# Two more expert matrices outside the ring in the second round, and a shorter way to the first group's places in a decoder trunk

## What was changed

The second round's downs 8 and 9 go to the annex places of the first round's pieces 7 and 10 once those are used, and no longer through the ring. The second and third rounds are written out ahead of the loop. The logits of each token chunk have a bank of their own, and VectorE works on chunk 0 as soon as it is complete. The members of the first group (the eight experts of rounds 0 and 1) are found by comparing each pair of its logits; the rest of the router (the argmaxes over all groups), the places of all experts and the counts move into the first round's body, between the gather and the later quarters. The fillers are 8 for 16 in the router and 3 for 6 ahead of the gather. The diff, without its smallest hunks (the names of the banks, the definition of `in_front`):

```diff
@@ -55,7 +55,9 @@
 GLA_PIECES, FOX_PIECES = 9, 12
 ANNEX = (6, 7, 10, 11)
 
-RING_FILLS = ROUNDS * PIECES - len(ANNEX)
+SECOND = (8, 9)
+
+RING_FILLS = ROUNDS * PIECES - len(ANNEX) - len(SECOND)
 
 FOX_BASE = GLA_PIECES + RING_FILLS
 MOE_BASE = [GLA_PIECES, FOX_BASE + FOX_PIECES]
@@ -204,7 +206,7 @@
 
 
 
-WAKE = {"start": 6, "router": 16, "down": 8, "gather": 6}
+WAKE = {"start": 6, "router": 8, "down": 8, "gather": 3}
 
 
 PAIRED = (4, 5, 7, 4)
@@ -436,8 +439,8 @@
             b = bank(p + key)[:, 0:2 * P]
             return b if by_tokens(p) else b.rearrange("p (u t) -> p u t", u=2)
 
-        def in_annex(k):
-            return sum(a < k for a in ANNEX)
+        def in_annex(k, places=ANNEX):
+            return sum(a < k for a in places)
 
         class Round:
 
@@ -447,7 +450,7 @@
             def __init__(self, it, off, split=False, last=False):
                 self.it, self.off, self.split = it, off, split
                 self.last = last
-                self.first = isinstance(it, int) and 2 * it + off == 0
+                self.first, self.second = (isinstance(it, int) and 2 * it + off == n for n in range(2))
 
             def times(self, per, n=0):
 
@@ -488,10 +491,14 @@
 
                 if rd.first and k in ANNEX and not self.overflow:
                     n = ANNEX.index(k)
-                    return annex[n], annex_landed[n], 16 * (self.layer + 1)
+                    return annex[n], annex_landed[n], 16 * ((self.layer if n == 0 else 2 * self.layer) + 1)
+                if rd.second and k in SECOND and not self.overflow:
+                    n = 1 + SECOND.index(k)
+                    return annex[n], annex_landed[n], 16 * (2 * self.layer + 2)
                 fill = PIECES * rd.off + k
                 if not self.overflow:
                     fill += self.base - (in_annex(k) if rd.first else len(ANNEX))
+                    fill -= 0 if rd.first else in_annex(k, SECOND) if rd.second else len(SECOND)
                 if self.overflow:
                     return ring[:, fill % RING, :], self.landed[fill % RING], 16 * (3 * rd.it + fill // RING + 1)
                 return ring[:, fill % RING, :], self.landed[fill % RING], 16 * (3 * rd.it + laps(fill))
@@ -505,9 +512,11 @@
                             body(Round(it, u))
                     return
                 body(Round(0, 0, split=True))
-                with eng.Fori(0, self.n_rounds // UNROLL - 1) as it:
+                body(Round(0, 1))
+                body(Round(0, 2))
+                with eng.Fori(0, self.n_rounds // UNROLL - 2) as it:
                     for u in range(UNROLL):
-                        body(Round(it, 1 + u))
+                        body(Round(it, 3 + u))
 
             def last_round(self):
                 return Round(self.n_rounds // UNROLL - 1, 1, last=True)
@@ -630,17 +639,22 @@
                             await_left(ph, rd, k - RING)
                         expert_piece(ph, rd, k)
 
-                second = Round(0, 1)
+                second, third = Round(0, 1), Round(0, 2)
+                for k in range(PIECES):
+                    if k < RING + len(SECOND):
+                        await_left(ph, first, (0, 1, 2, 3, 4, 5, 8, 9, 7, 10)[k])
+                    else:
+                        await_left(ph, second, k - RING - len(SECOND))
+                    expert_piece(ph, second, k)
                 for k in range(PIECES):
                     if k < RING:
-                        await_left(ph, first, (0, 1, 2, 3, 4, 5, 8, 9)[k])
+                        await_left(ph, second, (2, 3, 4, 5, 6, 7, 10, 11)[k])
                     else:
-                        await_left(ph, second, k - RING)
-                    expert_piece(ph, second, k)
+                        await_left(ph, third, k - RING)
+                    expert_piece(ph, third, k)
                 with sp.Fori(0, ROUNDS // UNROLL - 2) as it:
                     for u in range(UNROLL):
-                        whole(Round(it, 2 + u))
-                whole(Round(ROUNDS // UNROLL - 1, 0))
+                        whole(Round(it, 3 + u))
                 overflow(l)
                 whole(ph.last_round())
 
@@ -742,7 +759,7 @@
 
             def tables(l):
 
-                await_evacuated(pool, f"m{l}_pos")
+                await_evacuated(pool, f"m{l}_cnt")
                 pool.wait_ge(main[l].wsel_ready, l * ROUNDS + 1 + START)
                 pool.wait_ge(main[l].up_full, l * ROUNDS + 1 + START)
                 more, start, end, tmp = (ovr[:, i, :] for i in range(4))
@@ -798,7 +815,7 @@
 
             tables(0)
             pool.wait_ge(sem("tables_ready"), 1)
-            pool.wait_ge(main[0].up_full, 1 + START)
+            pool.wait_ge(main[0].y_full, 4 + START)
 
             step(g.memset(k_f[FD:P], 0.0))
             step(g.memset(q_f[FD:P], 0.0))
@@ -1053,33 +1070,40 @@
             last_out_part("g", GLA_AT["y0"], oT_g, 0)
 
             def router(l):
-                b = fill(f"m{l}_log")
                 pe.wait_ge(sem("wr_in"), 8 * 16)
 
                 def logits(t, chunks):
                     for c in chunks:
                         if c in (0, 4):
                             await_evacuated(pe, f"m{l}_xT{t}{c // 4}")
-                        mm = pe.matmul(b[:, t * P:t * P + GROUPS + NE], xT[:, c, t * P:(t + 1) * P], wr[:, l, c, :],
+                        mm = pe.matmul(bank(f"m{l}_log{t}")[:, 0:GROUPS + NE], xT[:, c, t * P:(t + 1) * P], wr[:, l, c, :],
                                        start=(c == 0), stop=(c == DC - 1))
                     return mm
 
 
-                fill(f"m{l}_pos")
+                fill(f"m{l}_log0")
                 logits(0, range(0, 4))
                 turn_h("gf"[l], l, 1)
-                logits(0, range(4, DC))
-                full(logits(1, range(DC)), f"m{l}_log")
+                full(logits(0, range(4, DC)), f"m{l}_log0")
+                fill(f"m{l}_log1")
+                full(logits(1, range(DC)), f"m{l}_log1")
                 b = fill(f"m{l}_pos")
                 stay_awake(b, WAKE["router"])
-                pe.wait_ge(sem("member"), l + 1)
+                pe.wait_ge(sem("member"), 2 * l + 1)
+                pe.matmul(b[:, 0:2 * PER], upto[:, 0:P], member[:, :, 0:PER], start=True, stop=False)
+                full(pe.matmul(b[:, PER:2 * PER], upto[:, P:2 * P], member[:, 0, 0:PER], start=False, stop=True),
+                     f"m{l}_pos")
+                stay_awake(PS[:, 6, :], WAKE["gather"])
+
+            def all_places(l):
 
                 both = member[:].rearrange("p t e -> p (t e)")
                 ones = upto[:, P:2 * P]
+                b = fill(f"m{l}_cnt")
+                pe.wait_ge(sem("member"), 2 * l + 2)
                 pe.matmul(b[:, 0:2 * NE], upto[:, 0:P], both, start=True, stop=False)
                 pe.matmul(b[:, NE:2 * NE], ones, member[:, 0, :], start=False, stop=True)
-                full(pe.matmul(b[:, 2 * NE:4 * NE], ones, both, start=True, stop=True), f"m{l}_pos")
-                stay_awake(bank(("g_y10", "f_y10")[l]), WAKE["gather"])
+                full(pe.matmul(b[:, 2 * NE:4 * NE], ones, both, start=True, stop=True), f"m{l}_cnt")
 
             def rounds(ph):
                 def quarter(j):
@@ -1197,13 +1221,16 @@
                         if rd.split and c == 3:
                             pe.wait_ge(ph.hid_ready, r)
                             split_gate_and_up(rd, r, range(0, 2))
+                    if rd.split:
+                        all_places(ph.layer)
+                        split_gate_and_up(rd, r, range(2, 6))
                     pe.wait_ge(ph.wsel_ready, ph.number(rd, 1))
                     for t in range(TC):
                         mm = pe.transpose(PS[:, 6, t * P:(t + 1) * P], wsel[:, t, :], ident[:])
                     mm.then_inc(ph.wsel_turned, 1)
                     pe.wait_ge(ph.hid_ready, r)
                     if rd.split:
-                        split_gate_and_up(rd, r, range(2, 8))
+                        split_gate_and_up(rd, r, range(6, 8))
                     else:
                         whole_gate_or_up(rd, r, 0)
                         if meets_fox:
@@ -1890,32 +1917,51 @@
                                               op0=ALU.subtract, op1=ALU.is_equal)
 
             def router(l):
-                await_full(dve, f"m{l}_log")
                 dve.wait_ge(sem("wr_in"), 8 * 16)
-                logs = bank(f"m{l}_log")[:, 0:TC * P].rearrange("p (t n) -> p t n", t=TC)
                 flat = lf[:].rearrange("p (t g) j -> p t (g j)", t=TC)
+                top_g, group_first = best_g[:, 0, :], best_g[:, 2, :]
+
+                first = lf[:].rearrange("p (t g) j -> p t g j", t=TC)[:, :, 0, :]
+                same, above = (wsel[:, i, :].rearrange("p (t j i) -> p t j i", t=TC, j=PER) for i in range(TC))
+                pairs = [P, PER, PER]
+                for t in range(TC):
```

(77 more changed lines are left out.)

## What the kernel has to compute

```python
def hier_moe(x, w_coarse, b_coarse, w_fine, b_fine, w_gate, w_up, w_down):   # 4 groups x 8 experts
    xt = x.reshape(b_ * s_, d)
    p_coarse = softmax(xt @ w_coarse + b_coarse)
    pc_top, g_idx = lax.top_k(p_coarse, 1)                     # one group per token
    lf = (xt @ w_fine + b_fine).reshape(-1, 4, 8)
    lf_sel = jnp.take_along_axis(lf, g_idx[:, :, None], axis=1)[:, 0]
    pf_top, j_idx = lax.top_k(softmax(lf_sel), 2)              # two experts in that group
    gate = pc_top * pf_top / sum(pf_top)
    e_idx = g_idx * 8 + j_idx
    # each expert: y = (silu(x @ w_gate[e]) * (x @ w_up[e])) @ w_down[e]
    y = grouped_experts(xt, e_idx, gate, w_gate, w_up, w_down)
    return y

for layer in range(2):
    h = h + mixer(rmsnorm(h), ...)
    h = h + hier_moe(rmsnorm(h), ...)                          # w_gate, w_up (32, 1024, 512), w_down (32, 512, 1024), f32
return rmsnorm(h, final_norm)
```

## The kernel as it stood

| what | before |
|---|---|
| median of 3 runs | 1189.27 us (1189.04 to 1190.85) |
| the profiled execution | 1191.45 us |
| its span | 1189.7 us, 14238 instructions |
| busy: TensorE (PE) | 858.1 us (72%) |
| busy: VectorE (DVE) | 312.5 us (26%) |
| busy: ScalarE (ACT) | 159.5 us (13%) |
| busy: GpSimd (POOL) | 81.4 us (7%) |
| memory read | 442.60 MB, 373 GB/s over the span |
| chain that ended last | DMA 49%, PE 45%, SPq 2%, DVE 2% |

### One profiled run, no edit

How to read it: one execution, slowest core, us unless ns; L and a number is a source line. 1 busy time by engine, 2 the same in 40 slices (tenths; PEclk the granted TensorE clock), 3 DMA queues, 4 the chain that set the end, 5 groups by cost and what they waited for, 6 DMA issues and landing times.

```text
span 1189.7 us, 14238 instructions
## 1 busy us (share of the span) xinstructions
PE 858.1 (72%) x5829; PEld 473.4 (40%) x5829; DVE 312.5 (26%) x714; ACT 159.5 (13%) x348; POOL 81.4 (7%) x145
## 2 busy tenths in 40 slices
PE   8999986747374738377999999994565646565666
PEld 7886633313131303133799965531222121222132
DVE  6784421101010101020576672320101011010122
ACT  2353210000000000000311262100000000000002
POOL 2000049000000000000000000180000000000000
PEclk9999998878787878779999999997877888787879
DMA  9965999999999999999974465899999999999995
GB/s 330 293 240 227 381 416 377 429 426 429 429 427 429 429 430 428 427 427 409 387 268 145 182 267 212 356 381 428 429 429 426 431 426 430 429 427 430 427 419 232
DMA packets 64006, 444.40 MB, mean 374 GB/s; under 512 B 11785, under 2 KB 11793, under 8 KB 42194
## 3 DMA queue, kind: packets, MB, share of 16 engines
q1 hardware_dynamic: 63442, 443.67, 90.7%
q10 hardware_dynamic: 512, 0.02, 0.0%
HBM read 442.60 MB, written 1.05 MB: 373 GB/s over the span
## 4 chain that ended last, share of the span: by engine, by line
DMA 49%; PE 45%; SPq 2%; DVE 2%; issue 1%; ACT 1%; DVEq 0%
DMA ring<-in_expert_w_up_dram 17%; DMA ring<-in_expert_w_down_dram 15%; DMA ring<-in_expert_w_gate_dram 15%; PE ps L1125 10%; PE ps L1165 7%; PE ps L903 7%; PE ps L899 6%; PE ps L915 5%; PE ps L1110 2%; SPq L596 2%; DMA ring<-in_gla_w_in_dram 1%; PE ps L859 1%; PE ps L835 1%; PE ps L1094 1%; PE ps L1063 1%
## 5 line engine op out<-in xcount | busy, mean ns | idle before, releaser
L1125 PE MATMUL ps<-ring,xT 128*32 128x512 f32 x1792 | 224.3, 658 | 145.7 <-DMA ring<-in_expert_w_up_dram 135.1
L1165 PE MATMUL ps<-ring,xT 128*32 128x512 f32 x960 | 140.3, 713 | 118.3 <-DMA ring<-in_expert_w_down_dram 115.6
L1125 PEld LDWEIGHTS ps<-ring,xT 128*32 128x32 f32 x1792 | 61.4, 120 | 298.2 <-issue 236.8
L1165 PEld LDWEIGHTS ps<-ring,xT 128*32 128x32 f32 x960 | 35.6, 128 | 207.8 <-issue 150.3
L2036 DVE TENSOR_TENSOR xT<-xT,ps 128x512 f32<-128x512 f32 x16 | 11.0, 688 | 382.8 <-PE ps L1125 362.1
L2056 DVE TENSOR_TENSOR xn<-xn,ps 128x512 f32<-128x512 f32 x52 | 35.8, 688 | 270.2 <-PE ps L1183 270.2
L1094 PE MATMUL ps<-area,h 128*128 128x128 f32 x512 | 69.3, 299 | 32.4 <-DVE area L2005 23.1
L1094 PEld LDWEIGHTS ps<-area,h 128*128 128x128 f32 x512 | 66.1, 212 | 45.9 <-issue 45.9
L1183 PE MATMUL ps<-xT,rstd_bc 128*128 128x512 f32 x128 | 59.6, 606 | 0.7 <-ACT xT L1468 0.7
L903 PE MATMUL ps<-ring 128*128 128x128 f32 x448 | 54.4, 279 | 0.4 <-DVE ring L1646 0.4
L903 PEld LDWEIGHTS ps<-ring 128*128 128x128 f32 x448 | 53.2, 195 | 1.0 <-issue 0.6
(11 more groups left out here) (279 smaller groups left out, 907.7 us busy)
## 6 DMA issues: line engine op xcount, KB each, us to landing
ring<-in_expert_w_gate_dram SPq DMA_DIRECT2D x62, 2048.0 KB, 19.7
ring<-in_expert_w_up_dram SPq DMA_DIRECT2D x62, 2048.0 KB, 19.7
ring<-in_expert_w_down_dram SPq DMA_DIRECT2D x58, 2048.0 KB, 21.6
ring<-in_gla_w_in_dram SPq DMA_DIRECT2D x5, 2048.0 KB, 14.8
ring<-in_kv_w_dram SPq DMA_DIRECT2D x4, 2048.0 KB, 19.9
ring<-in_fox_w_in_dram SPq DMA_DIRECT2D x4, 2048.0 KB, 20.3
ring<-in_gla_w_out_dram SPq DMA_DIRECT2D x2, 2048.0 KB, 11.3
area<-in_expert_w_gate_dram SPq DMA_DIRECT2D x2, 2048.0 KB, 10.9
```

Of the source, the lines that this page charges most:

```text
L1125: mm = pe.matmul(PS[quarter(j), a, :], xgT[:, c, quarter(j)], ws[j][:, c, :], start=(c == 0), stop=(c == DC - 1))
L1165: mm = pe.matmul(PS[quarter(j), 2 + half, :], hidT[:, f, quarter(j)], w, start=(f == 0), stop=(f == FC - 1))
```

## Measured

Run time went down by 0.58%.

| what | before | after |
|---|---|---|
| median of 4 runs | 1189.25 us (1189.04 to 1190.85) | 1182.55 us (1180.76 to 1184.68) |
| ratio | | 0.9942, 95% interval 0.9923 to 0.996 |
| the profiled execution, its span | 1191.45 us, 1189.7 us | 1184.68 us, 1182.9 us |

What follows compares the result with a forecast made beforehand. The stream of expert weights was taken to bound the kernel; 1189.3 us less 5.0 for the second rests and 3.8 for the first gave 1180.5 us, range 1177.5 to 1184.0.

Steps and rivals of the forecast that it cites:

- The sum: Whole kernel: 1189.3 us less 5.0 for the second rests and 3.8 for the first rests gives 1180.5 us.
- the second rest vanishes: DMA rest near 185-205 and 780-800 us: downs 8 and 9, sent early, cover it; gain 2.4 and 2.6 us.
- the router's chain frees the first quarter 1.9 us earlier per layer: First rest of each layer: VectorE ranks chunk 0 while chunk 1 is multiplied; gain 1.9 us per layer, 3.8 together.
- the rest of the router fits beside the first quarters: First round: deferred router work, 3.3 us on VectorE, fits beside two quarters whose releases give the queue 9.8 us of work.
- the feared slow case: First rest: half the fillers drop the clock, deferred router delays quarter 2; 5 us more per layer, 1194 us; slower: 0.03.
- one recovered there is gained at the end: First rounds: each microsecond of DMA rest recovered shortens the whole kernel by a microsecond; 5.0 and 3.8 us counted in full.

## Looking back

### Why the forecast held, and where its terms were wrong

The direction was right, and 1182.55 us lies in the range of 1177.5 to 1184.0. The sum, 1180.5, came within 2.1 us partly by luck: it counted 8.8 us of rest recovered where 11.3 were, and it let all of that reach the end, where 4.6 us did not.

The main cause of the outcome is that the DMA engines, which set the pace of both expert stretches at 426 to 431 GB/s, rest less in each layer's first two rounds: 15.2 us in four rests became 3.9 us. The first rest of a layer ends when TensorE has used the first quarter of the first round's gates and ups, the second when it has used the second round's gates. Two kernels, each with one half of the change and both with the rounds written out (whose price alone no run shows), show which part acts on which rest. With the two more downs outside the ring and the router as before, the kernel is 3.5 us faster (ratio to the kernel before 0.997, interval 0.9957 to 0.9983), and the DMA share from 185 to 205 us goes from 0.88 to 1.00. With the router's change and all of the second round's downs through the ring, the share from 145 to 155 us goes from 0.69 to 0.95, but the time hardly moves (0.9989, 0.9978 to 1.0). Both together give 0.9942 (0.9923 to 0.996).

- That the second rest vanishes, because two pieces of 2 MB last longer than it: right, in both layers. The forecast said 5.0 us for the two; counted in windows of 1 us they shrank by 5.9.
- That the router's chain frees the first quarter 1.9 us earlier per layer: right in kind, too small. It was 2.6 us in the first layer (145.59 for 148.21) and 2.6 in the second (4.2 of lead where 1.65 had been). In the first layer the member was written 2.3 us earlier (139.63 for 141.92), as 1.7 us remained of VectorE's 3.9 behind the first step on the last chunk (2.2 were forecast), and the way from there to the gather was 0.3 us shorter. The two first rests shrank by 5.4 us, for 3.8 in the forecast.
- That the rest of the router fits beside the first quarters: only nearly. Its products stand on TensorE's path, and from the first gather to the first product with the downs it is 21.46 us for 20.56, in both layers alike. Of the 2.6 us, 1.7 are left at the second round's gate. With the two downs outside the ring the DMA engines have work past that gate, and the 0.9 us cause no rest; with the router's change alone the first layer's second rest grew from 3.4 to 4.0 us.
- The fillers stood in the forecast only as a danger to the clock. They were a term of the sum: with 16 and 6 back, the product with the member starts 1.75 us after it could in both layers, and the ratio is 0.9963 (0.9949 to 0.9977; the interval overlaps the changed kernel's). Before the change they ended at 141.57 us, just ahead of the member at 141.92; once the member comes at 139.6 they are in the way. With half of them the granted clock stays at 1.00 from 135 to 155 us, so the feared slow case had no ground in this stretch.
- The step that failed is "one recovered there is gained at the end". Set the rests that each kernel lost (in one profiled execution each) beside the time that it gained, as the interval of its ratio gives it: the two downs alone 6.0 us of rest and 2.0 to 5.1 us of time, the router alone 5.8 and 0 to 2.6, the changed kernel 11.3 and 4.8 to 9.2, the same with 16 and 6 fillers 8.4 and 2.7 to 6.1. The time is less each time.
- One place where it goes is the product with the up matrices of a layer's last round. TensorE waits for their landing (3.7 to 9.4 us in these kernels and the one before), then begins at the lower of its two clock levels. The product takes 8.65 and 9.11 us in the two layers before the change and 9.72 and 9.41 after, so 1.1 and 0.3 us count against the change. With fillers in that wait it took 7.07 us in both layers, and the ratio went to 0.992 (0.9903 to 0.9936; it overlaps the changed kernel's). Most of what these fillers win the kernel before loses as well, so they do not show where the other 3.2 us of the 4.6 went.
- How much is lost differs from execution to execution. In the profiled one of the changed kernel the stream led by 5.3 us when the first layer's last ups were issued, and the second layer began only 1.65 us early. Of the 3.7 us lost, 0.9 went until the ups had landed (29.25 us for 28.34; no run tells why), 1.1 in their product and 1.6 in the forget gates (5.27 us for 3.72, mean granted clock from 578 to 588 us 0.66 for 0.85). The last 1.6 us are no steady cost of the change: the gates took 3.72 us in each half of it alone and with the 16 and 6 fillers back, and 4.14 with the fillers ahead of the ups. With the 16 and 6 fillers back nothing at all was lost at this place (a lead of 3.7 us at the issue, 3.9 where the second layer begins). What makes the clock fall at the forget gates, where TensorE had rested only 0.5 us, stays open, and so does how the loss divides in an execution near the median.

The Trainium skill, TensorE: Matmul & The Clock Gate, section "HAM oscillation — how this bites in real kernels", says that waits for a DMA between short bursts of matmuls put the array back to its lower clock each time, so that each burst starts cold. This case's trace agrees for the up products: TensorE waited 5.0 us for the last ups and then ran at 0.50, and without the idle wait it ran at 1.00. At the forget gates the trace shows a fall with no such wait ahead of it.

Also the Trainium skill, DMA: Bandwidth & Descriptors, section "Where 436 GB/s comes from", puts the ceiling of the ports into the on-chip memory at 435 GB/s. The trace agrees as far as it goes: from 185 to 205 and from 780 to 800 us, at an engines' share of 1.01, the changed kernel shows 427 and 428 GB/s. So a stretch like that is shortened by resting less or by moving fewer bytes.

### What to carry to other kernels

Where a stream of loads sets the pace, list the stretches in which it rests, find for each the release that ends it, and price a change by them. Work that is deferred from ahead of the first release to behind it can delay the second, unless the stream has places of its own to go on with. When a chain that fillers cover gets shorter, shorten the fillers with it. And carry the gain through to the end: ask at each handover from the stream to compute what clock the engine will have.

### What the runs showed of the hardware beyond that

Steps on VectorE that do not wait for each other start closer together than the ones that do. In the changed kernel's timeline two comparisons of 64 elements per partition start 0.13 us apart (136.99 and 137.12) though each takes 0.22 us, while in the kernel before two steps of the same size, of which the second waits for the first, start 0.25 us apart and take 0.22 us each:

```profile
136.99 0.22 DVE L1937 TENSOR_TENSOR area<-lf 128x64 f32<-128x64 f32 x1
137.12 0.22 DVE L1938 TENSOR_TENSOR area<-lf 128x64 f32<-128x64 f32 x1
```

```profile
139.90 0.22 DVE L1936 SCALAR_TENSOR_TENSOR rest<-hot_a,lf 128x64 f32<-128x64 f32 x1
140.15 0.22 DVE L1873 TENSOR_REDUCE best_f<-rest 128x8 f32<-128x64 f32 x1
```

And the same work on TensorE can take two lengths from one execution, and one layer, to the next. The second round's gather of 32 products took 5.46 or 5.47 us in eight of the twelve layers profiled here and 3.84 us in four, with the same wait of 2.4 to 2.5 us ahead of it; where it was long, the granted clock fell to 0.50 in it, and where it was short the clock stayed at 1.00. A difference of 1.6 us between two profiled executions may be this and not the change.
